# Three jobs tile by tile behind each norm, sums of squares tile by tile on TensorE, and an unrolled TensorE loop, in a one-layer decoder step

## The diff under test

The two extra weight places and the two extra places for squares are views on memory that other stages use. `weights(J)` gives a normed run's jobs 1 and 3 a place of their own and job 2 the second old one, so that three are prepared ahead. `square_of(t)` turns through four places (`sq` and `sil`), TensorE folds each of the 8 tiles of squares itself, and VectorE's additions into `acc` for pre norms are gone. `jobs_normed` runs job 1 with a lag of one tile and job 2 with a lag of four; in the feed-forward stages the lags are three and nine (job 2 then comes wholly behind the loop over tiles). The memory's transposes and its scaled copy `memT` move from before the mixing's pre norm to behind the first four jobs; the copies of `vtok` and of two small outputs move ahead of the spread of `post2`. In the feed-forward, the operand halves of job 4 are made in the other order, two ahead of the gates, and job 4 waits for them half by half. The loop over blocks on TensorE is written out.

```diff
-    pl.use("post1", "mem0", "mem1", "pre2")
+    pl.use("post1", "pre2")
     pl.job_run("glu0", 4)
-    pl.use("state0", "state1")
+    pl.use("state0", "state1", "mem0", "mem1")
...
+                   [("wpx", [P, 2, PARTS, KT, P], PDT), ("mix_x", [P, PARTS, KT, P], PDT)])
...
+                   [("xb", [P, 5 * PARTS * KH * HALF], PDT), ("ffn_x", [P, PARTS, KT, P], PDT)],
+                   [("xc", [P, above], PDT), ("q_x", [P, PARTS, KT, P], PDT)],
...
+        def square_of(t):
+            return (sq, sil)[t // 2 % 2][:, t % 2]
...
+        NORMED = {"ffn1": ra["ffn_x"], "glu0": rw["mix_x"], "q": ra["q_x"], "ffn2": ra["ffn_x"]}
+        def weights(J):
+            for name, place in NORMED.items():
+                i = J - pl.base[name][0]
+                if i in (1, 3):
+                    return place
+                if i == 2:
+                    return wp[:, 1]
+            return wp[:, J % 2]
+        def last_user(J):
+            for name in NORMED:
+                i = J - pl.base[name][0]
+                if i == 1 or name == "ffn1" and i in (0, 2):
+                    return None
+                if i == 2:
+                    return J - 3
+                if i == 4:
+                    return J - 4
+                if i == 5:
+                    return J - 3
+            return two_before(J)
...
-                    elif t in (0, 3):
-                        prepare(t // 3)
+                    elif t in (0, 2, 4):
+                        prepare(t // 2)
                     nc.scalar.activation(dst[:, 0, t], h[:, t], ACT.Copy, scale=gain[g][t]).then_inc(sums[pre]["hi"], 1)
-                    if t >= 2:
-                        act.wait_ge(*normed_to(pre, "added", t // 2))
-                    nc.scalar.activation(sq[:, t % 2], h[:, t], ACT.Square).then_inc(sums[pre]["squared"], 1)
-                prepare(pl.base[job][0] + 2)
-                root(pre, D, kind)
+                    if t >= 4:
+                        act.wait_ge(*normed_to(pre, "summed", t - 3))
+                    nc.scalar.activation(square_of(t), h[:, t], ACT.Square).then_inc(sums[pre]["squared"], 1)
+                root(pre, D, kind, lambda: prepare(pl.base[job][0] + 3))
...
-                    if e or not ahead:
+                    if not ahead:
...
                 def first_pair():
+                    act.wait_ge(normed, KT * STAGE[name] + KH)
+                    b_high(nb[:, P2, 0], B21)
+                    b_high(nb[:, P3, 0], B22)
...
                     gates(name, 0, ACT.Silu, True)
                     act.wait_ge(normed, KT * (STAGE[name] + 1))
                     b_high(nb[:, P1, 0], B11)
                     b_high(b12[:, 0], B12)
-                    b_high(nb[:, P2, 0], B21)
-                    b_high(nb[:, P3, 0], B22)
...
+                    if t == KT - 2:
+                        if job == "out":
+                            act.wait_ge(stored, 16 * 3)
+                        prepare(behind + 1)
+                def before_spread():
+                    prepare(behind + 2)
+                    if beside:
+                        beside()
+                root(post, D, beside=before_spread)
+            def rows_of_mix():
+                rows_turned("vtok", vtok)
+                wait_aux(act, "glup")
+                free_aux(nc.scalar.activation(osm[64:64 + LEFT, :], aux("glup")[0:LEFT, 0, :], ACT.Copy), "glup")
+                wait_aux(act, "glus")
+                free_aux(nc.scalar.activation(osm[0:NB * DEC, :], aux("glus")[0:NB * DEC, 0, :], ACT.Copy), "glus")
+            project("out", "post2", rows_of_mix)
...
-                if t % 2:
-                    dve.wait_ge(*normed_to(pre, "squared", t + 1))
-                    if t > 1:
-                        dve.wait_ge(*normed_to(pre, "summed", t // 2))
-                    V.tensor_tensor(acc[:, :], sq[:, 0], sq[:, 1], ALU.add).then_inc(sums[pre]["added"], 1)
-            def post_norm(post, g, pre=None, gpre=None, dst=n):
+            def post_norm(post, g, pre=None, gpre=None, dst=n, behind=None):
                 reciprocal(post)
-                for t in range(KT + 2):
-                    if t < KT:
-                        V.scalar_tensor_tensor(out=f[:, t], in0=f[:, t], scalar=gain[g][t], in1=R[:, :],
-                                               op0=ALU.mult, op1=ALU.mult).then_inc(sums[post]["scaled"], 1)
-                    if 1 <= t <= KT:
-                        dve.wait_ge(*normed_to(post, "scaled", t))
-                        V.tensor_tensor(h[:, t - 1], h[:, t - 1], f[:, t - 1], ALU.add).then_inc(sums[post]["done"], 1)
-                    if pre and t >= 2:
-                        low_part(pre, gpre, t - 2, dst)
+                if behind:
+                    prepare(pl.base[behind][0] + 2)
+                wait_freed(dve, post)
+                def scaled(t):
+                    V.scalar_tensor_tensor(out=f[:, t], in0=f[:, t], scalar=gain[g][t], in1=R[:, :],
+                                           op0=ALU.mult, op1=ALU.mult).then_inc(sums[post]["scaled"], 1)
+                def added(t):
+                    dve.wait_ge(*normed_to(post, "scaled", t + 1))
+                    V.tensor_tensor(h[:, t], h[:, t], f[:, t], ALU.add).then_inc(sums[post]["done"], 1)
+                def low(t):
+                    if pre:
+                        low_part(pre, gpre, t, dst)
+                scaled(0)
+                added(0)
+                scaled(1)
+                low(0)
+                scaled(2)
+                added(1)
+                for t in range(3, KT):
+                    scaled(t)
+                    added(t - 1)
+                    low(t - 2)
+                added(KT - 1)
+                low(KT - 2)
+                low(KT - 1)
             def pre_sum(pre, job):
-                prepare(pl.base[job][0] + 2)
                 reciprocal(pre)
+                prepare(pl.base[job][0] + 3)
+                wait_freed(dve, pre)
...
-                    prepare(J0 + 3)
+                    dve.wait_ge(normed, KT * (STAGE[name] + 1))
+                    b_low(0, nb[:, P2], B21)
+                    b_low(1, nb[:, P3], B22)
                     for e in range(2):
                         scale_gate(name, e)
-                    dve.wait_ge(normed, KT * (STAGE[name] + 1))
-                    b_low(0, nb[:, P1], B11)
-                    b_low(1, b12, B12)
-                    b_low(2, nb[:, P2], B21)
-                    b_low(3, nb[:, P3], B22)
+                    b_low(2, nb[:, P1], B11)
+                    b_low(3, b12, B12)
...
-            def sum_squares(name):
+            def sum_squares(name, first=None, second=None):
                 wait_slot(pe, pl.aux[name][1])
                 pe.wait_ge(*normed_to(name, "added", KT - 2))
                 fold_in(name, acc, True, False)
+                if first:
+                    first()
                 pe.wait_ge(*normed_to(name, "squared", KT))
                 fold_in(name, sq[:, (KT - 1) % 2], False, True).then_inc(filled, 1)
+                if second:
+                    second()
                 spread_out(name)
...
-            def jobs_normed(name, pre, count, src=n):
+            def jobs_normed(name, pre, count, src=n, lag=(1, 4)):
                 J, u = pl.base[name]
-                for t in range(KT + 2):
-                    if t in (0, 2):
-                        wait_slot(pe, u + t // 2)
+                def part(i, t):
                     if t == 0:
-                        pe.wait_ge(wlo, prepared(J) + 1)
+                        wait_slot(pe, u + i)
+                        pe.wait_ge(wlo, prepared(J + i) + 1)
+                    job_products(J + i, u + i, half_of(src), t)
+                for t in range(KT + 1):
                     if t < KT:
                         pe.wait_ge(*normed_to(pre, "ready", t + 1))
-                        job_products(J, u, half_of(src), t)
-                    if t >= 2 and t % 2 == 0:
-                        pe.wait_ge(*normed_to(pre, "added", t // 2))
-                        sum_tile(pre, t // 2 - 1, KT // 2, acc)
-                    if t == 2:
-                        pe.wait_ge(wlo, prepared(J + 1) + 1)
-                    if t >= 2:
-                        job_products(J + 1, u + 1, half_of(src), t - 2)
+                        part(0, t)
+                    if t:
+                        pe.wait_ge(*normed_to(pre, "squared", t))
+                        sum_tile(pre, t - 1, KT, square_of(t - 1))
+                    for i in (1, 2):
+                        if t >= lag[i - 1]:
+                            part(i, t - lag[i - 1])
+                left = [(i, t) for i in (1, 2) for t in range(max(KT + 1 - lag[i - 1], 0), KT)]
+                for i, t in left[:2]:
+                    part(i, t)
                 spread_out(pre)
-                for i in range(2, count):
+                for i, t in left[2:]:
+                    part(i, t)
```

(96 more changed lines are left out.)

36 lines of the change are left out of this document (11 added, 25 removed).

## The computation

```python
def rms_norm(x, g):
    return x * lax.rsqrt(jnp.mean(x * x, axis=-1, keepdims=True) + EPS) * g

def macaron_ffn(x, g_pre, w_gate, w_up, w_down, g_post):
    n = rms_norm(x, g_pre)
    f = (jax.nn.silu(n @ w_gate) * (n @ w_up)) @ w_down
    return x + 0.5 * rms_norm(f, g_post)

h = macaron_ffn(x, ...)                      # ffn1
# token mixing: z = rms_norm(h) @ w_in, split in u | v | a | gate
#   u * (tril(w_s) layer_norm(v) + b_s)  and  silu(layer_norm(causal_dwconv(a * sigmoid(gate))))
h = h + rms_norm(concat([out_a, out_b]) @ w_out, g_post)
# cross attention over 256 memory tokens, k and v = rms_norm(mem) @ w_k, w_v; sample group: cached k, v
h = h + rms_norm(softmax(q k^T / 16) v @ w_o, g_post)
h = macaron_ffn(h, ...)                      # ffn2
```

## Baseline

| what | value |
|---|---|
| device time, median of 3 | 1697.29 us (1690.14 to 1700.57) |
| the profiled execution: its own time | 1697.08 us |
| the profiled execution: span | 1695.3 us |
| TensorE busy (matmul) | 1606.7 us, 95% of the span, 11770 matmuls |
| VectorE busy | 1020.0 us, 60%, 1315 instructions |
| ScalarE busy | 700.3 us, 41%, 1204 instructions |
| mean granted TensorE clock | 0.972 of full speed |
| instruction DMA queue (q8) | 1.67 MB |

### One profiled run, no edit

One profiled execution on the slowest core, in us unless ns is written; L12 is line 12 of the kernel. 1 busy time (PEld: TensorE's weight loads), 2 busy tenths in 40 slices (PEclk: granted clock), 3 DMA queues, 4 the chain that ended last, 5 costly groups with the idle time before them and its releaser, 6 DMA issues.

```text
span 1695.3 us, 28429 instructions
## 1 busy us (share of the span) xinstructions
PE 1606.7 (95%) x11770; PEld 1552.8 (92%) x11770; DVE 1020.0 (60%) x1315; ACT 700.3 (41%) x1204; POOL 185.2 (11%) x167
## 2 busy tenths in 40 slices
PE   6999999999999979999989999789999999999997
PEld 5899999999999979997979769689999999999996
DVE  3863585476367556999344432677367547636744
ACT  4452353255145343642443333445145325415531
POOL 2020120021022000000010010002022012102200
PEclk7999999999999989999989999799999999999997
DMA  4223232233223231223333552023222323322221
GB/s 145 75 75 96 79 100 92 66 94 124 68 83 100 100 107 51 78 98 109 127 120 132 174 175 75 25 75 100 75 83 92 100 76 100 100 75 82 93 76 56
DMA packets 137903, 159.16 MB, mean 94 GB/s; under 512 B 3197, under 2 KB 130769, under 8 KB 137768
## 3 DMA queue, kind: packets, MB, share of 16 engines
q1 hardware_dynamic: 132192, 138.16, 25.5%
q0 software_dynamic: 5488, 19.10, 3.2%
q10 hardware_dynamic: 96, 0.02, 0.0%
HBM read 152.22 MB, written 5.40 MB: 93 GB/s over the span
## 4 chain that ended last, share of the span: by engine, by line
PE 83%; DVE 12%; ACT 3%; issue 1%; DMA 0%; POOL 0%; ACTq 0%; DVEq 0%; POOLq 0%
PE slot L1769 40%; PE slot L1893 37%; DVE f L1573 4%; DVE wp L1202 1%; PE slot L1813 1%; ACT wp L684 1%; PE slot L1827 1%; PE slot L2117 1%; DVE f L1238 1%; PE slot L2136 1%; PE slot L1797 1%; DVE h L1242 1%; DVE f L1282 1%; DVE folded L1217 1%; DVE f L1580 1%
## 5 line engine op out<-in xcount | busy, mean ns | idle before, releaser
L1893 PE MATMUL slot<-nb,wu 128*128 128x288 f32 x4704 | 632.7, 295 | 10.4 <-issue 5.7
L1893 PEld LDWEIGHTS slot<-nb,wu 128*128 128x128 f32 x4704 | 628.4, 188 | 12.6 <-issue 7.9
L1769 PE MATMUL slot<-mid,wp 128*128 128x288 f32 x4176 | 573.1, 298 | 25.7 <-DVE wp L1202 15.1
L1769 PEld LDWEIGHTS slot<-mid,wp 128*128 128x128 f32 x4176 | 563.9, 191 | 31.9 <-issue 24.3
L684 ACT ACTIVATE wp<-raw 128x1024 fp32r<-128x1024 f32 x120 | 127.1, 1059 | 367.3 <-PE slot L1769 340.3
L1202 DVE TENSOR_TENSOR wp<-raw,wp 128x1024 fp32r<-128x1024 f32 x120 | 147.0, 1225 | 138.2 <-ACT wp L684 138.2
L1769 PE MATMUL slot<-n,wp 128*128 128x288 f32 x1152 | 166.4, 306 | 10.8 <-DVE n L1224 10.8
L609 POOL TENSOR_TENSOR raw<-raw,q 128x512 f32<-128x512 f32 x56 | 80.3, 1434 | 873.0 <-DVE wu L1338 561.0
L1769 PEld LDWEIGHTS slot<-n,wp 128*128 128x128 f32 x1152 | 160.7, 196 | 15.0 <-issue 13.6
L1466 DVE TENSOR_TENSOR f<-slot,f 128x576 f32<-128x576 f32 x48 | 36.3, 756 | 134.6 <-PE slot L1769 134.6
L1343 DVE TENSOR_TENSOR wu<-q,wu 128x1024 fp32r<-128x1024 f32 x56 | 88.1, 1572 | 24.6 <-ACT wu L799 23.4
(11 more groups left out here) (245 smaller groups left out, 1416.6 us busy)
## 6 DMA issues: line engine op xcount, KB each, us to landing
raw<-in_ffn_w_gate_dram SPq DMA_DIRECT2D x32, 1024.0 KB, 5.3
raw<-in_ffn_w_up_dram SPq DMA_DIRECT2D x32, 1024.0 KB, 5.4
raw<-in_ffn_w_down_dram SPq DMA_DIRECT2D x32, 1024.0 KB, 4.9
raw<-in_mix_w_in_dram SPq DMA_DIRECT2D x8, 1024.0 KB, 5.4
kring<-in_cache_mem_k_dram POOLq DMA_DIRECT2D x6, 1024.0 KB, 5.4
raw<-in_xattn_w_k_dram SPq DMA_DIRECT2D x4, 1024.0 KB, 4.9
raw<-in_xattn_w_v_dram SPq DMA_DIRECT2D x4, 1024.0 KB, 4.9
raw<-in_mix_w_out_dram SPq DMA_DIRECT2D x4, 1024.0 KB, 5.1
```

The lines of the kernel that those rows point to most:

```text
L1769: ins = pe.matmul(slot(u)[:, half, 0:HALF], wp[:, J % 2, wi, kt], X(xi, kt, half), start=kt == 0 and k == 0, stop=kt == KT - 1 and k == le ...
L1893: ins = pe.matmul(dst[:, 0:HALF], wu[:, p, wi, kt], nb[:, p, xi, kt], start=start and kt == 0 and k == 0, stop=kt == KH - 1 and k == len(P ...
```

## Timing with the edit

The kernel needs nearly the same time, 0.4% less.

| | before | after |
|---|---|---|
| device time, median of 20 runs each | 1693.51 us | 1687.19 us |
| lowest and highest | 1688.91, 1700.57 | 1681.86, 1689.82 |
| ratio to before, 95% interval | | 0.996 (0.995 to 0.9969) |
| the profiled execution: its own time | 1697.08 us | 1687.19 us |
| the profiled execution: span | 1695.3 us | 1685.4 us |

The account below looks back on a forecast made before the run. TensorE, busy 95% of the span, was taken as the bound. Mixing 8, query 9, second feed-forward 5.5, first 2 and loops 5.7 make 30 us, less 3 for later waits: 1697 - 27 = 1670 us, between 1655 and 1688.

Parts of the forecast that it names:

- the 24.5 us that were forecast for the norms: The four norms' shares: mixing 8 us, query 9, second feed-forward 5.5, first feed-forward 2.
- the third job: Mixing and query norms: five eighths to all of a third job, 4 to 6 us, moves into TensorE's idle time.
- VectorE's chain sets the pace, and TensorE has too little to do.: Around the norms: VectorE's chain was taken as the limit, with TensorE short of work beside it.
- The additions taken from VectorE (2.7 us for each norm): At each pre norm: four additions of 0.67 us leave VectorE's chain, counted as 2.7 us less.
- mostly in idle time: At each norm: the 16 added small folds take some 2 us, mostly while TensorE is idle.
- The memory's scaled copy moved (4.24 us): Mixing norm: ScalarE's 4.24 us for memT leave the front, so the first tile comes 4 us earlier.
- The convolution on VectorE, for which the forecast took off 4 us: Behind the mixing norm: the convolution is VectorE's own chain, so of 12 us only 8 were counted.
- Half of the idle time behind the feed-forward's norm (3 us): Second feed-forward: half of the 6.3 us idle behind its norm goes; with 2.7 us of chain, together 5.5.
- The loop (5.7 us): Feed-forward blocks: writing out TensorE's loop removes its fetch gaps, 5.7 us.
- The prediction's strongest way to the other side: Norms: low clock makes TensorE the limit, written-out code still pauses for instructions; no norm gain, about 1702 us.

## Afterwards

### Why the prediction was right about the loop and wrong about the norms

Forecast were 27 us less, to 1670 us. Measured were 6.3 us less (1693.51 to 1687.19 us, ratio 0.996, 0.995 to 0.9969). Faster was right and the time lies within the range, by 0.8 us of its upper end, but less than a quarter of the gain came: a change of over 1% was given 0.76, and what was measured, 0.4%, stood at 0.2. The first 3.8 us of the way from 1697 us were no gain: three executions had put the old kernel that much too high.

**The main cause.** The gain that did come is mostly the written-out loop: alone, in the old kernel, it gave a ratio of 0.9969 (0.9958 to 0.9979), 5.3 us. By the medians all the work at the norms together is worth what is left, 1 to 2 us, which these runs cannot tell from nothing. The traces are kinder to it: the query stage took 74.4 and 74.5 us in the two kernels with the old norms and 72.5 to 72.8 us in five with the new ones, the second feed-forward's norm and jobs 85.9 us in both against 83.3 to 84.0 us. Some 4 us thus come back in every trace; what of the medians takes part of it back is not shown. Either way it is far from the 24.5 us that were forecast for the norms.

It gave so little because TensorE was not idle where the third job was put. In the old kernel 7.8 us of the query norm's 36 us were idle on TensorE, and 7.3 of them lay ahead of the third tile; from 889.15 us on it had only the 0.47 us ahead of the spread (start and length in us, then the instruction; in brackets the idle time before it and what ended it):

```profile
882.52 1.78 PE L1769 MATMUL slot<-n,wp 128*128 128x288 f32 x6 [3.03 <-DVE n L1224]
884.56 1.81 PE L1769 MATMUL slot<-n,wp 128*128 128x288 f32 x6 [0.26 <-DVE n L1224]
887.44 1.78 PE L1769 MATMUL slot<-n,wp 128*128 128x288 f32 x6 [1.08 <-DVE n L1224]
889.15 0.71 PE L1819 MATMUL slot<-acc,ones 128*32 128x144 f32 x8
889.79 4.52 PE L1769 MATMUL slot<-n,wp 128*128 128x288 f32 x24
...
903.79 1.25 PE L1827 MATMUL slot<-folded,ident 128*128 128x144 f32 x8 [0.47 <-DVE folded L1217]
```

The mixing norm's row is alike: 9.4 of its 9.9 idle us lay ahead of the third tile. In the kernel after, VectorE has made the last operand part of the query norm at 890.1 us, and TensorE folds the last tile of squares at 900.5 us:

```profile
888.32 1.75 DVE L1278 SCALAR_TENSOR_TENSOR n<-h,gvec,n 128x576 fp32r<-128x576 f32 x2
901.39 1.05 DVE L1273 RECIPROCAL folded<-folded 128x144 f32<-128x144 f32 x1 [11.32 <-ACT folded L748]
```

and TensorE's row between them has no wait in it; one tile of three jobs with its fold takes 892.39 - 889.44 = 2.95 us:

```profile
889.44 0.45 PE L1892 MATMUL slot<-sil,ones 128*32 128x144 f32 x8
889.82 1.05 PE L1842 MATMUL slot<-n,q_x 128*128 128x288 f32 x6
890.71 1.75 PE L1842 MATMUL slot<-n,wp 128*128 128x288 f32 x12
892.39 0.45 PE L1892 MATMUL slot<-sq,ones 128*32 128x144 f32 x8
...
900.46 0.45 PE L1892 MATMUL slot<-sil,ones 128*32 128x144 f32 x8
```

**"VectorE's chain sets the pace, and TensorE has too little to do."** This step failed, and it carried the sum. It held for the wait ahead of the first tile and for the first two or three tiles, not for the rest of the loop. Idle time was read as an average of a 36 us stretch, and a third job was taken to fill it; but the job's parts are placed from the fifth tile on, where TensorE is already behind. With the third job moved wholly behind the loop the kernel took 1686.59 us, no more than with it (1687.19); by the ratios to the old kernel, 0.9971 and 0.996, it is 1.9 us slower, which the intervals do not tell from nothing. Of the 5 us that were counted for the job in each of two norms nothing is seen.

**The additions taken from VectorE (2.7 us for each norm).** VectorE did get lighter, but the end of the loop is TensorE's, and there the eight folds in place of four cost time: 2.95 us less 18 matmuls at 0.133 us leaves 0.55 us for a fold, 2.2 us a norm. They were forecast as "mostly in idle time". With the pairs added on VectorE again the kernel took 1682.54 us; the mixing and query stages became 1.4 and 1.9 us shorter, and the second feed-forward's, with only two jobs in its loop, 1.7 us longer. In the first feed-forward, whose loop has two jobs too but no post norm on VectorE, nothing was lost by the pairs. So the step was right for one of the four loops.

**The memory's scaled copy moved (4.24 us).** The first tile of the mixing norm does come sooner: 9.3 us behind the end of ffn1 instead of 13.5. Little of these 4.2 us is left at the end of the stage, which took 50.1 us before and 48.4 after; with the old norms and only the loop written out it took 48.8 us, so that between 0.4 and 1.7 us were gained. The 16 transposes that go with the copy stood in TensorE's idle time before; they now take 1.9 us between busy jobs, and the folds take 2.2. The convolution on VectorE, for which the forecast took off 4 us, was not what held the gain: TensorE waits 0.9 us for it before and after.

**Half of the idle time behind the feed-forward's norm (3 us).** The idle time stayed: 4.05 us at job 3 became 4.11 us at job 4, each for a part of weights that VectorE makes. With job 4's weights made earlier, a wait of 2.58 us stands at job 6 and the stage is as long as before that edit, 83.3 us. What that stage did gain, 2.6 us, is the start: the first tile comes 8.1 us behind the last job instead of 11.3, since a copy of weights of 1.06 us stands no more ahead of ScalarE's last square, the spread's matmuls take 1.25 us instead of 2.29, and VectorE takes the first tile at once.

**The loop (5.7 us).** Right in size, 5.3 us alone (3.6 to 7.1), and in part by luck: the two block stretches of the traces became only 3.5 us shorter. Nor is it a fixed price. With the loop put back into the new kernel the time was 1699.79 us, 12.6 us more, and 7.3 us above the old kernel with the same loop (ratio 1.0043): behind a return TensorE stops 1.70 us, runs one matmul, stops 2.81 us again, and goes on at a granted clock of 0.53 for some 3 us. So the 5.3 us of the loop and the 1 to 2 us of the norms are shares in this pair of kernels only. The Trainium skill, "Runtime: NRT & Kernel Launch", section "Instruction fetch mechanics", says that a taken branch whose target lies outside the two pages that are held has to wait for the target's page. By that rule the second stop would be the next page, when the target stands just ahead of a page's end; the trace agrees with the first stop, and for the second it shows only its place and its 2.81 us, and the cause stays open.

**The low clock.** The prediction's strongest way to the other side said that at the low clock three jobs a tile become the limit and that the norms then give nothing. The first half is not what happened, since TensorE is the limit at the full clock too (windows of the kernel after: granted 0.50 from 875.7 to 884.8 us, 0.98 from 884.8 to 904 us). Its outcome for the norms was close to what was measured; its other half, that the written-out loop saves nothing, was wrong. Twelve matmuls put into the wait ahead of the first tile gave that tile the full clock and no time (1688.01 us): TensorE waits again, 2.47 us, ahead of the second. The Trainium skill, "TensorE: Matmul & The Clock Gate", section "HAM oscillation — how this bites in real kernels", tells of waits between pieces of work that bring the clock down each time; the six matmuls at 1.06 us, the wait, and the next six at 1.81 us agree.

**What stays open.** The profiled executions differ by 9.9 us, of which 2.0 lie ahead of the first transposes, where a load of the gains lands 2 us sooner. That load landed after 7.5 us in the run with the loop alone written out and after 5.3 to 6.2 us in all runs with the new norms; the diff does not touch it, and no run isolates it. The executions that were profiled lie 3.6 us (old kernel) and 3.0 us (loop alone written out) above their medians, which is as much as some of the stages compared. Nor is it shown what the low clock at the second and third tiles costs.

### What to carry to other kernels

Before work is moved into idle time, look where in the stretch the idle time lies and which engine ends the stretch: compare the last instruction of the supposed pacemaker with the last one of the engine that is to be filled. A window's mean mixes a wait at its start, time at a low clock that counts as busy, and a part that is already full. Work moved from the pacemaker to the other engine (additions turned into folds) pays only while the pacemaker stays the pacemaker, so settle it for each loop by what either engine has to do for one tile.

### What was not expected of the hardware

- A return of TensorE's loop cost 1.5 to 1.8 us in one kernel, and in another, with the same loop, 6.3 and 5.9 us in the first feed-forward and 1.6 and 1.5 us in the second. The dear ones show two stops, in the first of them of 1.70 and 2.81 us, then a granted clock of 0.53 for some 3 us, and 87.83 us for a run that takes 86.39 us without a return.
- The same 64 matmuls of 128x256 took 13.81 us in three profiled executions and 14.45 to 15.50 us in five, with the same 2.0 us wait ahead of them; the mean granted clock of the surrounding 25 us was 1.00 in the kernel before (13.81 us) and 0.93 in the one after (15.37 us). A difference of 1.6 us between two single traces can be this.
- A wait named "issue" was a wait for another engine: matmuls that started 0.1 us behind the end of VectorE's low part of their weights.
